# Expert stage of a hybrid trunk: three of eight output sums held in PSUM, one bank for the dot products, and a new order of work on each engine

## The chip, the cores and the metric

The kernel runs on one core of one Trainium2 chip. The metric is the device time of one execution in microseconds (us), taken as the median of several runs; lower is better. A profile is one further execution, recorded by the hardware profiler.

## What is computed

The kernel is one layer of a sequence model on 1024 tokens of width 1024: a mixer of three kinds of attention, and then an expert layer. The change touches the expert layer alone. Cut to what matters:

```python
def peer_block(hb, w_q, keys, u, v):          # hb: (tokens, 1024)
    ...                                       # routing: 8 heads pick 16 of 16384 experts for each token
    idx, g = picked_experts, softmax(best_scores)
    act = gelu(einsum('thkd,td->thk', u[idx], hb))
    return einsum('thk,thkd->td', g * act, v[idx])
x = x + gate2 * peer_ffn(h)
```

For 512 of the 1024 tokens (tiles 4 to 7) the kernel computes this densely: the 16384 experts are taken as 128 chunks of 128; for each chunk it multiplies all of its `u` with all 512 tokens, applies gelu, multiplies by a gate matrix `g` that is zero where an expert wasn't picked, and multiplies by the chunk's `v`. For the other 512 tokens (tiles 0 to 3) the dot products were made in earlier stages, and the expert stage gathers the picked rows of `v` by indirect DMA, scales and adds them.

## The kernel before

The program is a sequence of blocks: projections, attention, routing, a block that builds the gate matrix, and last `experts` (line 2003), which the change edits. Within a block each engine runs its own list of instructions in the written order, and semaphores order the engines among each other. There is no planner: the order on each engine is what the code writes.

`experts` runs 64 stages of two half steps (`c` = 0 and 1), one chunk `n = 2s + c` for each half step. Single float32 precision is had by splitting a number into a high part that TensorE takes exactly and the rest (`uhi`/`ulo`, `vhi`/`vlo`, `whi`/`wlo`, `hi`/`lo` of the tokens), with three matmuls for one product. In stage s:

- TensorE (`pe`): for each half step the 24 matmuls of `dot_products` (128 experts by 512 tokens, 8 slices of the width times 3 parts), then half of `outputs(s - 1)`: four of the eight output sums of the stage before. An output sum is a tile of 128 tokens by 512 columns, and `product` makes it of 6 matmuls. A stage thus has 96 matmuls, all with 512 columns. Two of the eight sums (`held`) stay in PSUM for the whole block; the six others (`y`, two banks in turn) are added into `total` in SBUF by VectorE every stage. TensorE's order is y0, y1, held0, y2 behind the first dot products and y3, y4, held1, y5 behind the second. A y may be overwritten when the sum two before it has been added (`y_added`).
- ScalarE (`act`): rounds `v` to `vhi` (L2202), gelu in place on the dots (L2204), rounds `u` of the next stage to `uhi` (L1515), rounds the weights to `whi` (L2212), and scales 16 half rows of gathered `v` a stage into two banks of PSUM (`products`, L2183).
- VectorE (`dve`): `low_v` (two instructions), `weigh` (dots times g, L2246), `low_u` (two), `low_weights` (to `wlo`), six `add`s of y (L2235), and 16 `add_row`s (L2266), which free the two banks of `products`.
- GpSimd (`pool`): issues 16 indirect DMAs a stage, 8 of gathered rows of `v` and 8 of activations.
- SyncE (`sp`): issues the loads of u, g and v two chunks or more ahead.

PSUM has eight banks: two for dots, two held, two y, two for products. So the dots of a chunk can be made while ScalarE and VectorE still work on those of the chunk before: `dot_products(n)` waits for `low_weights(n - 2)`.

Of the kernel before, what the change touches and what calls it, by code (L numbers as in the profile page):

```python
# [2002 lines left out]
def experts(nc, k, d, hi, lo, total, scratch, acts, sparse, x1, result, stream):  # L2003
# [4 lines left out]
    CH = KEYS  # L2008
    ST = CH // 2
    NY = 2 * NB_TILES  # L2010
    HELD = NY // 4
    ADDED = NY - HELD
    PER = PICKS // ST
    assert PER == RING
    with ExitStack() as ctx:
# [7 lines left out]
        ring = sb("ex_ring", [P, RING, D])  # L2023
        pick = sb("ex_pick", [P, P, NA])
        present = sb("ex_present", [P, 2, PER])
        dots = ps("ex_dots", [P, 2, TBD])
        held = ps("ex_held", [P, HELD, HALF])
        y = ps("ex_y", [P, 2, HALF])
        prod = ps("ex_prod", [P, 2, HALF])
# [4 lines left out]
        gated, result_ready, stored = map(sem, ("ex_gated", "ex_result_ready", "ex_stored"))  # L2034
# [21 lines left out]
        with nc.Block(no_gpsimd_drain=True) as block:  # L2056
            @block.sync
            def _(sp):
                def load_g(n, c):
                    if isinstance(n, int):  # L2060
                        src = scratch[:, :, n].rearrange("b i t -> i b t")
                    else:
                        src = scratch[:, :, bass.ds(n, 1)].rearrange("b i j t -> i b (j t)")
                    sp.dma_start(g[:, c].rearrange("p (b t) -> p b t", b=NB), src).then_inc(g_in[c], 16)

                for c in range(2):
                    sp.wait_ge(stream.ulo_ready, c + 1)
                    stream.load_u(sp, 2 + c, c)
                stream.stores_done(sp)
                for c in range(2):  # L2070
                    load_g(c, c)

                def stage(s, b, first, last):
                    for c in range(2):
                        n = 2 * s + c
                        if not last:
                            sp.wait_ge(ulo_ready, n + 3)
                            stream.load_u(sp, n + 4, c)
                        if not last or n + 2 < CH:
                            sp.wait_ge(weighted, n + 1)  # L2080
                            load_g(n + 2, c)
                            sp.wait_ge(vlo_ready, n + 1)
                            stream.load_v(sp, n + 2, c)

                run(sp, stage)
                for t in range(NT):
                    sp.wait_ge(prod_ready, 2 * (PICKS - RING + t + 1))
                    sp.dma_start(ring[:, t], x1[t * P:(t + 1) * P, :]).then_inc(x1_in[t], 16)
                for t in range(NT):
                    sp.wait_ge(result_ready, t + 1)  # L2090
                    sp.dma_start(result[t * P:(t + 1) * P, :], total[:, t]).then_inc(stored, 16)
                sp.wait_ge(stored, 16 * NT)
# [32 lines left out]
            def _(pe):  # L2125
                def dot_products(n, c, first):
                    pe.wait_ge(uhi_ready, n + 1)
                    if not first:
                        pe.wait_ge(wlo_ready, n - 1)
                    for kk in range(KD):  # L2130
                        for b in (hi, lo):
                            nc.tensor.matmul(dots[:, c], uhi[:, c, kk], b[:, kk], start=kk == 0 and b is hi, stop=False)  # L2132
                    pe.wait_ge(ulo_ready, n + 1)
                    for kk in range(KD):
                        mm = nc.tensor.matmul(dots[:, c], ulo[:, c, kk], hi[:, kk], start=False, stop=kk == KD - 1)  # L2135
                    mm.then_inc(dots_ready, 1)

                def product(dst, b, n, opens, closes):
# [9 lines left out]
                def outputs(s, b, part, opens, closes):  # L2148

                    pe.wait_ge(wlo_ready, 2 * s + 2)  # L2150
                    pe.wait_ge(vlo_ready, 2 * s + 2)
                    for n in range(3 * part, 3 * part + 3):
                        if n == 3 * part + 2:
                            product(held[:, part], b, part, opens, closes).then_inc(held_ready, 1)
                            pe.wait_ge(y_added, ADDED * s + n - 1)
                        elif not opens or n >= 2:
                            pe.wait_ge(y_added, ADDED * s + n - 1)
                        product(y[:, n % 2], b, HELD + n, True, True).then_inc(y_ready, 1)

                def stage(s, b, first, last):  # L2160
                    for c in range(2):
                        dot_products(2 * s + c, c, first and b == 0)
                        if not first or b:
                            outputs(s - 1, 1 - b, c, first, False)

# [5 lines left out]
            def _(act):  # L2171
# [17 lines left out]
                def stage(s, b, first, last):  # L2189
# [30 lines left out]
            def _(dve):  # L2220
# [5 lines left out]
                    dve.wait_ge(dots_ready, n - 1)  # L2226
                    stream.low_u(dve, n, c)

                def add(s, n, first):
                    dst = total[:, NA + (HELD + n) // 2, n % 2 * HALF:(n % 2 + 1) * HALF]  # L2230
                    dve.wait_ge(y_ready, ADDED * s + n + 1)
                    if first:
                        nc.vector.tensor_copy(dst, y[:, n % 2]).then_inc(y_added, 1)
                    else:
                        nc.vector.tensor_tensor(dst, dst, y[:, n % 2], ALU.add).then_inc(y_added, 1)  # L2235

                def low_v(s, b, c):
                    dve.wait_ge(vhi_ready, 2 * s + c + 1)
# [4 lines left out]
                def weigh(s, c):  # L2243
                    dve.wait_ge(g_in[c], 16 * s + 16)
                    dve.wait_ge(gelu_ready, 2 * s + c + 1)
                    nc.vector.scalar_tensor_tensor(dots[:, c], g[:, c], 1.0, dots[:, c], ALU.mult, ALU.mult).then_inc(weighted, 1)  # L2246

                def low_weights(s, b, c):
                    dve.wait_ge(whi_ready, 2 * s + c + 1)
                    low_part(wlo[:, b, c], whi[:, b, c], dots[:, c]).then_inc(wlo_ready, 1)  # L2250

                def weigh_picks(s, b, turn):
                    at = bass.ds(PER * s, PER)
# [15 lines left out]
                def stage(s, b, first, last):  # L2269
# [8 lines left out]

                    def sums(n):
                        if not opening:  # L2280
                            add(s - 1, n, first)

                    for c in range(2):
                        n = 2 * s + c
                        if not first:
                            dve.wait_ge(y_ready, ADDED * s - ADDED)
                        low_v(s, b, c)
                        if first:
                            weigh(s, c)
                            sums(3 * c)  # L2290
                            low_u(n + 2, c)
                            low_weights(s, b, c)
                            sums(3 * c + 1)
# [12 lines left out]
                        rows(c, 3, 5)  # L2306
                        sums(3 * c + 2)
                        rows(c, 5, 8)

                run(dve, stage)  # L2310

                def finish(t):
                    if t in range(NA, NA + HELD // 2):
                        for half in range(2):
                            at = slice(half * HALF, (half + 1) * HALF)
                            last = nc.vector.tensor_tensor(total[:, t, at], held[:, 2 * (t - NA) + half],
                                                           k.gate2[:, at], ALU.mult)
# [7 lines left out]
                weigh_picks(ST - 1, 1, ST // 2 - 1)  # L2325
                for j in range(2 * PER):
                    add_row(ST - 1, j, False)
                    if j % 2 and j // 2 < ADDED:
                        add(ST - 1, j // 2, False)
# [152 lines left out]
```

## Time and profile before

| what | value |
|---|---|
| time, median of 3 runs | 3217.58 us (3215.61 to 3218.89) |
| span of the profiled execution, first to last instruction | 3492.1 us |
| first matmul of the expert block | at 1790.1 us |
| last matmul of the expert block | at 3465.8 us |
| TensorE busy, share of the span | 91% |
| VectorE, ScalarE, GpSimd busy | 70%, 48%, 44% |

The profile gives the span alone; the profiled execution's whole time isn't told, and the span is by itself 274.5 us longer than the median of the runs that weren't profiled. Times within the profile count from the first instruction. A matmul's end in the profile is modelled, and matmuls overlap, so the pitch (from one start to the next) tells the engine's rate and not the duration. The same holds for VectorE and ScalarE, whose instructions start before the one ahead of them has ended.

### The profile page before, as it was taken

The numbers are of one execution on the slowest core, as the hardware profiler recorded it, in microseconds if no ns is written. First come the engines' busy times: TensorE is split into PE (matmuls) and PEld (weight loads), VectorE is DVE, ScalarE is ACT, GpSimd is POOL, SyncE is SP. The second block draws the span as 40 slices with busy tenths as digits, with TensorE's granted clock in tenths as the row PEclk, the third lists the DMA queues.
The fourth block names the chain that finished last, engine by engine and source line by source line (L and its number), as shares of the span: only waits on it lengthen the run. The fifth ranks groups of instructions, "written<-read, shape, count | busy, mean of one in ns | idle before, by whom it ended". The sixth has DMA issues, their size and how long they took to land.

```text
span 3492.1 us, 49503 instructions
## 1 busy us (share of the span) xinstructions
PE 3192.0 (91%) x14956; PEld 2577.3 (74%) x14956; DVE 2453.1 (70%) x5180; ACT 1676.2 (48%) x2260; POOL 1545.0 (44%) x1329
## 2 busy tenths in 40 slices
PE   6999889979999999999989988898998899889986
PEld 3799556768888878888867777676777677777765
DVE  4631555536888886666638888788887787878878
ACT  2210244323333244444436666666666666666655
POOL 2000335134333233333346666566666666666653
PEclk8999789989999999999999999999999999999998
DMA  5610000223323234544567878787777778778877
GB/s 203 211 52 24 16 25 1 79 86 106 111 88 110 81 116 160 208 163 168 199 228 253 273 257 279 246 273 258 265 262 264 249 264 268 257 263 267 270 246 243
DMA packets 325789, 645.32 MB, mean 185 GB/s; under 512 B 169264, under 2 KB 170688, under 8 KB 322752
## 3 DMA queue, kind: packets, MB, share of 16 engines
q1 hardware_dynamic: 233280, 337.63, 29.0%
q0 software_dynamic: 91264, 272.96, 23.2%
q10 hardware_dynamic: 1152, 33.55, 2.3%
q8 instruction: 51, 0.84, 0.1%
q14 instruction: 42, 0.34, 0.0%
HBM read 568.52 MB, written 75.50 MB: 184 GB/s over the span
## 4 chain that ended last, share of the span: by engine, by line
PE 26%; DVE 14%; issue 12%; another core or an unknown queue 5%; ACT 4%; DVEq 1%; ACTq 0%; DMA 0%; SPq 0%
PE ga_dots L1470 8%; DVE total L2266 6%; PE ex_y L2142 5%; PE ex_dots L2132 4%; PE ga_dots L1474 4%; PE gm_prod L1929 3%; DVE total L2235 3%; ACT ex_vhi L2202 2%; PE ex_dots L2135 2%; DVE px_ulo L1520 2%; DVE ex_wlo L2223 1%; DVE ex_vlo L2223 1%; ACT ex_prod L2183 1%; DVE ex_dots L2246 1%
## 5 line engine op out<-in xcount | busy, mean ns | idle before, releaser
L2183 ACT ACTIVATE ex_prod<-ex_ring,ex_present 128x512 f32<-128x512 f32 x1024 | 693.3, 686 | 542.3 <-DVE total L2266 366.9
L2102 POOL DMA_INDIRECT ex_ring<-peer_v_dram,sp_row x512 | 537.6, 1050 | 472.2 <-ACT ex_prod L2183 345.2
L2266 DVE TENSOR_TENSOR total<-total,ex_prod 128x512 f32<-128x512 f32 x1016 | 671.3, 682 | 22.2 <-ACT ex_prod L2183 11.6
L2097 POOL DMA_INDIRECT ex_pick<-act_scratch,sp_place x512 | 492.7, 962 | 177.0 <-issue 156.2
L1460 POOL TENSOR_TENSOR px_ulo<-px_u,px_uhi 128x1024 fp32r<-128x1024 f32 x128 | 310.2, 2426 | 549.6 <-ACT px_uhi L1454 549.4
L2142 PE MATMUL ex_y<-ex_vhi,ex_whi 128*128 128x512 f32 x768 | 321.2, 418 | 150.0 <-DVE total L2235 134.4
L2132 PE MATMUL ex_dots<-h_hi_b,px_uhi 128*128 128x512 f32 x1024 | 421.2, 411 | 4.2 <-PEq L1887 4.1
L2132 PE MATMUL ex_dots<-h_lo_b,px_uhi 128*128 128x512 f32 x1024 | 417.1, 407 | 0.0
L2235 DVE TENSOR_TENSOR total<-total,ex_y 128x512 f32<-128x512 f32 x378 | 258.2, 683 | 210.6 <-remote 163.9
L1987 DVE TENSOR_SCALAR gm_b_hot<-gm_iota,second_T,gate_T 128x128 f32<-128x128 f32 x512 | 258.5, 575 | 169.3 <-PE gm_prod L1929 166.5
L2142 PE MATMUL ex_y<-ex_vhi,ex_wlo 128*128 128x512 f32 x768 | 313.6, 408 | 6.8 <-issue 6.7
L2142 PEld LDWEIGHTS ex_y<-ex_vhi,ex_whi 128*128 128x128 f32 x768 | 147.8, 192 | 228.8 <-DVE total L2235 176.5
L2142 PE MATMUL ex_y<-ex_vlo,ex_whi 128*128 128x512 f32 x768 | 311.9, 406 | 4.3 <-issue 4.2
L2135 PE MATMUL ex_dots<-h_hi_b,px_ulo 128*128 128x512 f32 x1024 | 255.1, 390 | 5.9 <-issue 5.7
L2132 PEld LDWEIGHTS ex_dots<-h_hi_b,px_uhi 128*128 128x128 f32 x1024 | 207.6, 203 | 52.2 <-issue 5.0
L2132 PEld LDWEIGHTS ex_dots<-h_lo_b,px_uhi 128*128 128x128 f32 x1024 | 205.9, 201 | 46.2
L1470 PE MATMUL ga_dots<-h_hi_a,px_uhi 128*128 128x512 f32 x576 | 229.9, 399 | 0.0
L2135 PEld LDWEIGHTS ex_dots<-h_hi_b,px_ulo 128*128 128x128 f32 x1024 | 192.0, 188 | 46.8 <-issue 7.3
L1470 PE MATMUL ga_dots<-h_lo_a,px_uhi 128*128 128x512 f32 x576 | 224.5, 390 | 0.0
L2223 DVE SCALAR_TENSOR_TENSOR ex_vlo<-ex_vhi,px_v 128x512 fp32r<-128x512 f32 x256 | 165.8, 689 | 35.2 <-ACT ex_vhi L2202 25.9
L2142 PEld LDWEIGHTS ex_y<-ex_vhi,ex_wlo 128*128 128x128 f32 x768 | 150.7, 196 | 42.3 <-issue 9.7
L1520 DVE SCALAR_TENSOR_TENSOR px_ulo<-px_uhi,px_u 128x512 fp32r<-128x512 f32 x256 | 164.9, 686 | 18.5 <-ACT px_uhi L1515 18.5
(299 smaller groups left out, 6450.4 us busy)
## 6 DMA issues: line engine op xcount, KB each, us to landing
px_u<-peer_u_dram SPq DMA_DIRECT2D x256, 512.0 KB, 3.6
px_v<-peer_v_dram SPq DMA_DIRECT2D x128, 512.0 KB
gate_scratch<-gm_out ACTq DMA_DIRECT2D x8, 4096.0 KB, 11.9
ex_g<-gate_scratch SPq DMA_DIRECT2D x128, 256.0 KB
act_scratch<-ga_act SPq DMA_DIRECT2D x72, 256.0 KB, 2.1
w_in_raw<-w_ada_dram SPq DMA_DIRECT2D x64, 256.0 KB, 4.1
act_scratch<-ra_act SPq DMA_DIRECT2D x56, 256.0 KB, 2.2
w_ada_half<-w_ada_dram SPq DMA_DIRECT2D x4, 2048.0 KB, 14.0
```

Source lines behind the costliest of these rows:

```text
L1460: eng.tensor_tensor(self.ulo[:, c], self.u[:, c], self.uhi[:, c].bitcast(F32), ALU.subtract).then_inc(self.ulo_ready, 1)
L1470: self.nc.tensor.matmul(self.ps[:, c], self.uhi[:, c, kk], b[:, kk], start=kk == 0 and b is self.hi, stop=False)
L1987: last = nc.vector.tensor_scalar(b_hot[:, g % 2, t], iota[:], second_T[:, token], gate_T[:, token], ALU.is_equal, ALU.mult)
L2097: nc.gpsimd.indirect_dma_start(weights[:, i:i + 1], None, places, bass.IndirectOffsetOnAxis(ap=picks[:, i:i + 1], axis=0)).then_inc(pick_i ...
L2102: nc.gpsimd.indirect_dma_start(ring[:, i], None, rows, bass.IndirectOffsetOnAxis(ap=which[:, RING * s + i:RING * s + i + 1], axis=0)).then ...
L2132: nc.tensor.matmul(dots[:, c], uhi[:, c, kk], b[:, kk], start=kk == 0 and b is hi, stop=False)
L2135: mm = nc.tensor.matmul(dots[:, c], ulo[:, c, kk], hi[:, kk], start=False, stop=kk == KD - 1)
L2142: mm = nc.tensor.matmul(dst, w[:, b, c, t * P:(t + 1) * P], x[:, b, c, half * HALF:(half + 1) * HALF], start=opens and c == 0 and w is whi ...
L2183: nc.scalar.activation(prod[:, h], ring[:, i, h * HALF:(h + 1) * HALF], ACT.Copy, scale=present[:, b, i:i + 1]).then_inc(prod_ready, 1)
L2223: return nc.vector.scalar_tensor_tensor(dst, high.bitcast(F32), -1.0, full, ALU.mult, ALU.add)
L2235: nc.vector.tensor_tensor(dst, dst, y[:, n % 2], ALU.add).then_inc(y_added, 1)
L2266: nc.vector.tensor_tensor(total[:, t, at], total[:, t, at], prod[:, h], ALU.add).then_inc(row_added, 1)
```

## The change

Three sums are held in PSUM and five added; the third bank for held comes from dots, which has one bank now. So `dot_products(n)` waits for `low_weights(n - 1)`. TensorE's order is y0, held0, y1, held1 behind the first dot products and y2, held2, y3, y4 behind the second. With five y a stage the two banks change roles from stage to stage (`(n + b) % 2`), and the fifth add is made by VectorE in the next stage's first half step (`carried`). VectorE and ScalarE begin a half step with the chain gelu, weigh, whi, wlo, and round `u` and then `v` after it. SyncE issues g first, then u, then v.

```diff
-    HELD = NY // 4
+    HELD = 3
     ADDED = NY - HELD
...
-        dots = ps("ex_dots", [P, 2, TBD])
+        dots = ps("ex_dots", [P, TBD])
...
                         n = 2 * s + c
+                        if not last or n + 2 < CH:
+                            sp.wait_ge(weighted, n + 1)
+                            load_g(n + 2, c)
                         if not last:
                             sp.wait_ge(ulo_ready, n + 3)
                             stream.load_u(sp, n + 4, c)
                         if not last or n + 2 < CH:
-                            sp.wait_ge(weighted, n + 1)
-                            load_g(n + 2, c)
                             sp.wait_ge(vlo_ready, n + 1)
                             stream.load_v(sp, n + 2, c)
...
                     pe.wait_ge(uhi_ready, n + 1)
                     if not first:
-                        pe.wait_ge(wlo_ready, n - 1)
+                        pe.wait_ge(wlo_ready, n)
...
-                    for n in range(3 * part, 3 * part + 3):
-                        if n == 3 * part + 2:
-                            product(held[:, part], b, part, opens, closes).then_inc(held_ready, 1)
+                    for n in (range(2, 5) if part else range(2)):
+                        if not opens or n >= 2:
                             pe.wait_ge(y_added, ADDED * s + n - 1)
-                        elif not opens or n >= 2:
-                            pe.wait_ge(y_added, ADDED * s + n - 1)
-                        product(y[:, n % 2], b, HELD + n, True, True).then_inc(y_ready, 1)
+                        product(y[:, (n + b) % 2], b, HELD + n, True, True).then_inc(y_ready, 1)
+                        if n < HELD:
+                            product(held[:, n], b, n, opens, closes).then_inc(held_ready, 1)
...
-                        dot_products(2 * s + c, c, first and b == 0)
+                        dot_products(2 * s + c, c, first and b == 0 and c == 0)
...
                         n = 2 * s + c
+                        act.wait_ge(dots_ready, n + 1)
+                        nc.scalar.activation(dots[:], dots[:], ACT.Gelu).then_inc(gelu_ready, 1)
+                        products(c, 0, 1)
+                        act.wait_ge(weighted, n + 1)
+                        nc.scalar.activation(whi[:, b, c], dots[:], ACT.Copy).then_inc(whi_ready, 1)
+                        products(c, 1, 2)
+                        if not last or n + 2 < CH:
+                            split_u(n + 2, c, s + 1)
+                        products(c, 2, 4)
                         act.wait_ge(v_in[c], 16 * s + 16)
                         if not first:
                             act.wait_ge(y_ready, ADDED * s - ADDED)
                         nc.scalar.activation(vhi[:, b, c], v[:, c], ACT.Copy).then_inc(vhi_ready, 1)
-                        act.wait_ge(dots_ready, n + 1)
-                        nc.scalar.activation(dots[:, c], dots[:, c], ACT.Gelu).then_inc(gelu_ready, 1)
-                        if not first:
-                            products(c, 0, 1)
-                        if not last or n + 2 < CH:
-                            split_u(n + 2, c, s + 1)
-                        if not first:
-                            products(c, 1, 2)
-                        act.wait_ge(weighted, n + 1)
-                        nc.scalar.activation(whi[:, b, c], dots[:, c], ACT.Copy).then_inc(whi_ready, 1)
-                        products(c, 0 if first else 2, 8)
+                        products(c, 4, 8)
...
+                def carried(s, b, first):
+                    if not first:
+                        add(s - 2, b, ADDED - 1, False)
+                    elif b:
+                        nc.vector.memset(total[:, NT - 1, HALF:], 0.0).then_inc(cleared, 1)
+                        dve.wait_ge(cleared, 1)
...
                     for c in range(2):
                         n = 2 * s + c
+                        weigh(s, c)
+                        if c:
+                            sums(1)
+                        else:
+                            carried(s, b, first)
+                        rows(c, 0, 1)
+                        low_weights(s, b, c)
+                        rows(c, 1, 2)
+                        sums(2 * c)
+                        if not last or n + 2 < CH:
+                            low_u(n + 2, c)
+                        rows(c, 2, 4)
+                        if c:
+                            sums(3)
+                        rows(c, 4, 5)
                         if not first:
                             dve.wait_ge(y_ready, ADDED * s - ADDED)
                         low_v(s, b, c)
-                        if first:
-                            weigh(s, c)
-                            sums(3 * c)
-                            low_u(n + 2, c)
-                            low_weights(s, b, c)
-                            sums(3 * c + 1)
-                            sums(3 * c + 2)
-                            rows(c, 0, 8)
-                            continue
-                        weigh(s, c)
-                        sums(3 * c)
-                        rows(c, 0, 1)
-                        if not last or n + 2 < CH:
-                            low_u(n + 2, c)
-                        rows(c, 1, 2)
-                        low_weights(s, b, c)
-                        rows(c, 2, 3)
-                        sums(3 * c + 1)
-                        rows(c, 3, 5)
-                        sums(3 * c + 2)
                         rows(c, 5, 8)
```

After the last stage VectorE makes the carried add and five more in between the last rows, and the last multiplication by `gate2` takes three sums from PSUM in place of two.

## Rows read from the trace of the kernel before

**Rows 1.** The page's first lines: span, and each engine's busy us (share), instructions.

```profile
span 3492.1 us, 49503 instructions
PE 3192.0 (91%) x14956; PEld 2577.3 (74%) x14956; DVE 2453.1 (70%) x5180; ACT 1676.2 (48%) x2260; POOL 1545.0 (44%) x1329
```

**Rows 2.** Windows by stage: busy us (instructions) of each engine, clock, DMA.

```profile
core 0: us, PE busy (x) PEld busy (x) DVE busy (x) ACT busy (x) POOL busy (x), PEclk, DMA share, GB/s
...
1300.00:1780.00 480.00, 480.00 (x2613) 415.59 (x2612) 311.89 (x540) 229.73 (x197) 163.22 (x68) 1.00 0.48 173
1850.00:3440.00 1590.00, 1432.61 (x5886) 1133.95 (x5885) 1288.43 (x2147) 1008.10 (x1473) 988.74 (x983) 0.96 0.79 262
```

**Rows 3.** Tiles ex_dots and ex_y: ns min/median/max, first and last start.

```profile
L2132 PE MATMUL ex_dots<-h_hi_b,px_uhi x1024: 387/389/766, 1790.1 to 3443.3; 128*128 128x512 f32 x171
...
L2142 PE MATMUL ex_y<-ex_vhi,ex_wlo x768: 387/389/632, 1810.1 to 3465.8; 128*128 128x512 f32 x192
```

**Rows 4.** Timeline: sixteen matmuls in a row that wait for nothing, first and last.

```profile
2410.58 0.39 PE L2132 MATMUL ex_dots<-h_hi_b,px_uhi 128*128 128x512 f32 x1
...
2413.98 0.39 PE L2132 MATMUL ex_dots<-h_lo_b,px_uhi 128*128 128x512 f32 x1
```

**Rows 5.** Waits in 1850:3440: engine and line, releaser: us, times, longest.

```profile
PEld ex_y L2142 <- DVE total L2235: 173.7, 98, 5.2
DVE total L2235 <- remote: 163.9, 51, 5.0
PE ex_y L2142 <- DVE total L2235: 132.6, 88, 4.7
```

**Rows 6.** Timeline: the last matmul of a y5, and VectorE's add of it.

```profile
2563.46 0.40 PE L2142 MATMUL ex_y<-ex_vhi,ex_wlo 128*128 128x512 f32 x1
...
2571.83 0.69 DVE L2235 TENSOR_TENSOR total<-total,ex_y 128x512 f32<-128x512 f32 x1 [4.38 <-PE ex_y L2142]
```

**Rows 7.** Timeline of VectorE: weigh, add, row; the next half step's weigh.

```profile
2549.96 0.69 DVE L2246 SCALAR_TENSOR_TENSOR ex_dots<-ex_g,ex_dots 128x512 f32<-128x512 f32 x1
2550.56 0.68 DVE L2235 TENSOR_TENSOR total<-total,ex_y 128x512 f32<-128x512 f32 x1
2551.16 0.68 DVE L2266 TENSOR_TENSOR total<-total,ex_prod 128x512 f32<-128x512 f32 x1
...
2560.78 0.69 DVE L2246 SCALAR_TENSOR_TENSOR ex_dots<-ex_g,ex_dots 128x512 f32<-128x512 f32 x1
```

**Rows 8.** Timeline near the end: dots' last eight matmuls, gelu, weigh, whi.

```profile
3443.72 1.98 PE L2135 MATMUL ex_dots<-h_hi_b,px_ulo 128*128 128x512 f32 x8
...
3445.73 0.58 ACT L2204 ACTIVATE ex_dots<-ex_dots 128x512 f32<-128x512 f32 x1 [1.26 <-PE ex_dots L2135]
...
3446.41 0.70 DVE L2246 SCALAR_TENSOR_TENSOR ex_dots<-ex_g,ex_dots 128x512 f32<-128x512 f32 x1 [0.55 <-ACT ex_dots L2204]
...
3447.45 0.59 ACT L2212 ACTIVATE ex_whi<-ex_dots 128x512 fp32r<-128x512 f32 x1
```

**Rows 9.** Timeline near the end: an add of y, and matmuls that waited for it.

```profile
3456.79 0.68 DVE L2235 TENSOR_TENSOR total<-total,ex_y 128x512 f32<-128x512 f32 x1
...
3457.52 0.50 PE L2142 MATMUL ex_y<-ex_vhi,ex_whi 128*128 128x512 f32 x1 [1.87 <-DVE total L2235]
...
3457.86 0.39 PE L2142 MATMUL ex_y<-ex_vlo,ex_whi 128*128 128x512 f32 x1
```

**Rows 10.** Lines in 1850:3440: GpSimd's indirect DMAs, count, busy us, mean ns.

```profile
L2102 POOL DMA_INDIRECT ex_ring<-peer_v_dram,sp_row x492 | 518.7, 1054 | 451.4 <-ACT ex_prod L2183 327.7 <-issue 123.7
L2097 POOL DMA_INDIRECT ex_pick<-act_scratch,sp_place x491 | 471.5, 960 | 150.1 <-issue 150.1
```

**Rows 11.** Timeline of the block's opening: the first three dot products, weigh.

```profile
1790.10 0.77 PE L2132 MATMUL ex_dots<-h_hi_b,px_uhi 128*128 128x512 f32 x1 [4.10 <-PEq L1887]
1790.66 0.63 PE L2132 MATMUL ex_dots<-h_lo_b,px_uhi 128*128 128x512 f32 x1
1791.09 0.63 PE L2132 MATMUL ex_dots<-h_hi_b,px_uhi 128*128 128x512 f32 x1
...
1795.53 1.64 SPq L2064 DMA_DIRECT2D ex_g<-gate_scratch  x2
...
1796.60 1.98 PE L2135 MATMUL ex_dots<-h_hi_b,px_ulo 128*128 128x512 f32 x8
...
1798.41 0.39 PE L2132 MATMUL ex_dots<-h_hi_b,px_uhi 128*128 128x512 f32 x1
...
1801.51 0.70 DVE L2246 SCALAR_TENSOR_TENSOR ex_dots<-ex_g,ex_dots 128x512 f32<-128x512 f32 x1 [2.28 <-DMA ex_g<-gate_scratch]
...
1804.14 0.47 PE L2132 MATMUL ex_dots<-h_hi_b,px_uhi 128*128 128x512 f32 x1
```

More of the change, by code:

```diff
@@ L2033, in experts @@
         x1_in = [sem(f"ex_x1_in{i}") for i in range(RING)]
-        gated, result_ready, stored = map(sem, ("ex_gated", "ex_result_ready", "ex_stored"))
+        gated, result_ready, stored, cleared = map(sem, ("ex_gated", "ex_result_ready", "ex_stored", "ex_cleared"))
         vhi_ready, vlo_ready, dots_ready, gelu_ready, weighted, whi_ready, wlo_ready, \
@@ L2128, in dot_products @@
                     if not first:
-                        pe.wait_ge(wlo_ready, n - 1)
+                        pe.wait_ge(wlo_ready, n)
                     for kk in range(KD):
                         for b in (hi, lo):
-                            nc.tensor.matmul(dots[:, c], uhi[:, c, kk], b[:, kk], start=kk == 0 and b is hi, stop=False)
+                            nc.tensor.matmul(dots[:], uhi[:, c, kk], b[:, kk], start=kk == 0 and b is hi, stop=False)
                     pe.wait_ge(ulo_ready, n + 1)
                     for kk in range(KD):
-                        mm = nc.tensor.matmul(dots[:, c], ulo[:, c, kk], hi[:, kk], start=False, stop=kk == KD - 1)
+                        mm = nc.tensor.matmul(dots[:], ulo[:, c, kk], hi[:, kk], start=False, stop=kk == KD - 1)
                     mm.then_inc(dots_ready, 1)
@@ L2227, in low_u, with add @@
                     stream.low_u(dve, n, c)
-                def add(s, n, first):
-                    dst = total[:, NA + (HELD + n) // 2, n % 2 * HALF:(n % 2 + 1) * HALF]
+                def add(s, b, n, first):
+                    dst = total[:, NA + (HELD + n) // 2, (HELD + n) % 2 * HALF:((HELD + n) % 2 + 1) * HALF]
                     dve.wait_ge(y_ready, ADDED * s + n + 1)
                     if first:
-                        nc.vector.tensor_copy(dst, y[:, n % 2]).then_inc(y_added, 1)
+                        nc.vector.tensor_copy(dst, y[:, (n + b) % 2]).then_inc(y_added, 1)
                     else:
-                        nc.vector.tensor_tensor(dst, dst, y[:, n % 2], ALU.add).then_inc(y_added, 1)
+                        nc.vector.tensor_tensor(dst, dst, y[:, (n + b) % 2], ALU.add).then_inc(y_added, 1)
+                def carried(s, b, first):
[4 more added lines that the diff above has]
+                        dve.wait_ge(cleared, 1)
                 def low_v(s, b, c):
@@ L2245, in weigh @@
                     dve.wait_ge(gelu_ready, 2 * s + c + 1)
-                    nc.vector.scalar_tensor_tensor(dots[:, c], g[:, c], 1.0, dots[:, c], ALU.mult, ALU.mult).then_inc(weighted, 1)
+                    nc.vector.scalar_tensor_tensor(dots[:], g[:, c], 1.0, dots[:], ALU.mult, ALU.mult).then_inc(weighted, 1)
                 def low_weights(s, b, c):
                     dve.wait_ge(whi_ready, 2 * s + c + 1)
-                    low_part(wlo[:, b, c], whi[:, b, c], dots[:, c]).then_inc(wlo_ready, 1)
+                    low_part(wlo[:, b, c], whi[:, b, c], dots[:]).then_inc(wlo_ready, 1)
                 def weigh_picks(s, b, turn):
@@ L2280, in sums @@
                         if not opening:
-                            add(s - 1, n, first)
+                            add(s - 1, 1 - b, n, first)
                     for c in range(2):
                         n = 2 * s + c
+                        weigh(s, c)
[13 more added lines that the diff above has]
+                        rows(c, 4, 5)
                         if not first:
@@ L2312, in finish @@
                 def finish(t):
-                    if t in range(NA, NA + HELD // 2):
+                    if 0 <= 2 * (t - NA) < HELD:
                         for half in range(2):
-                            at = slice(half * HALF, (half + 1) * HALF)
-                            last = nc.vector.tensor_tensor(total[:, t, at], held[:, 2 * (t - NA) + half],
-                                                           k.gate2[:, at], ALU.mult)
+                            at, group = slice(half * HALF, (half + 1) * HALF), 2 * (t - NA) + half
+                            source = held[:, group] if group < HELD else total[:, t, at]
+                            last = nc.vector.tensor_tensor(total[:, t, at], source, k.gate2[:, at], ALU.mult)
                     else:
@@ L2327, in _ @@
                     add_row(ST - 1, j, False)
+                    if j == 0:
+                        carried(ST, 0, False)
                     if j % 2 and j // 2 < ADDED:
-                        add(ST - 1, j // 2, False)
+                        add(ST - 1, 1, j // 2, False)
                 dve.wait_ge(row_added, 2 * PICKS)
```

## Prediction

> **What bounds the kernel now.** I read the spans and busy shares first [rows 1]: TensorE is busy for 91% of the span, VectorE for 70%, so the question is where TensorE still waits. The windows by stage [rows 2] show that it doesn't before the expert block: in 1300 to 1780 us it is busy throughout, at a granted clock of 1.00. In the expert block it is at 90%, and the block is half the kernel. Its first matmul starts at 1790.1 us and its last at 3465.8 [rows 3]. The code has 64 stages of 96 matmuls, 6144 in all, so in the profiled execution a stage takes 26.2 us. Matmuls that wait for nothing start every 3.40 / 15 = 0.2267 us [rows 4], which makes 21.76 us a stage and 1392.8 us for the block. So 283 us of the profiled block are waits.
>
> The view of waits [rows 5] says that TensorE waits for VectorE's adds of y (98 and 88 times) and VectorE's adds wait for something that the profile can't name (51 times). One such case [rows 6]: the last matmul of a y5 ends, as modelled, at 2563.86, yet the add starts at 2571.83, after 4.38 us of idling. Nothing in between is shown that could hold it for 7.97 us. In the profiled execution TensorE's results are released late, and everybody waits for everybody.
>
> Are these waits there in the timed runs? The profiled span is 274.5 us longer than their median, so a sum can't be made against it as it stands. I count from the other side. Outside the block's matmuls the profile has 1790.1 us before and 3492.1 - 3465.8 = 26.3 us after. 3217.6 - 1790.1 - 26.3 leaves 1401.2 us for the 6144 matmuls, 0.2281 us each: 8.4 us over the pitch in the whole block. If the rest of the kernel takes as long without the profiler, a timed stage is 21.76 us and at most 0.13 more, TensorE never waits for long, and there is nearly nothing to win for a change that leaves the 96 matmuls alone. This is the choice on which the forecast rests.
>
> A second loop is close behind. VectorE's instructions start 0.60 us apart, and from one weigh to the next it took 10.82 us in a half step in which it waited only for ScalarE [rows 7]: 21.64 us a stage, 0.12 under TensorE's.
>
> **The change part by part.** Times below count from the modelled end of a half step's dot products.
>
> One add fewer: VectorE goes from 34 to 33 large instructions a stage, 0.60 us less. VectorE isn't what sets the stage, so I count it as worth little: at most the 8.4 us, at least nothing; I take 2.
>
> The new order of sums: in the second half step y4 needs the bank of y2, so the add of y2 must be done. TensorE reaches y4 after y2, held2 and y3, 18 matmuls: 19 pitches after the start of the last dot matmul, 4.31 - 0.39 = 3.92 us after its end. The add can't be earlier than this chain: gelu starts 0.03 after the dots' end and takes 0.58, weigh starts 0.10 after gelu [rows 8]; then VectorE's list is weigh, add of y1, row, wlo, row, add of y2, five steps of 0.60 [rows 7], the add takes 0.68, and a waiting matmul starts 0.05 after an add's end [rows 9]. 0.03 + 0.58 + 0.10 + 3.00 + 0.68 + 0.05 = 4.44 us. TensorE waits 0.52 us. The matmul behind one that waited starts 0.34 after it and not 0.23 [rows 9], so 0.11 more: 0.63 us a stage, in 63 stages 39.7 us. No cover can hide it, since the chain starts from TensorE's own dots. Bounds: without the three hops and the 0.11 it is 0.34 (21 us); with one wait of 0.24 us for a product ahead of it, 0.87 (55 us).
>
> The same chain for y3 and, by way of the carried add, y1: only one step of 0.60, 2.04 us, and TensorE asks after 12 matmuls, at 2.56. Covered by 0.52 us; if VectorE starts later than that, these wait too.
>
> One bank for dots: the next dots need wlo. 0.71 + 3 x 0.60 + 0.68 + 0.05 = 3.24 us, with whi (0.59) on ScalarE beside VectorE's add and row [rows 8]. TensorE has 24 matmuls of output sums in between and asks at 25 pitches - 0.39 = 5.28. Covered, by 2.04 us; cost nothing. The Trainium skill (Perfetto Trace Analysis, Optimizing Tensor Performance) says that independent matmul groups should rotate through PSUM banks so that the evacuation of one overlaps the next, which speaks against this edit. By that alone each of 128 chunks would show its 3.2 us, some 400 us; here the outputs of the stage before lie in between, and no row shows that rule's loss in the steady part.
>
> In the opening that cover is missing: there are no outputs yet. Now dots 0, 1, 2 run through, and dots 2 start at 1804.14 [rows 11]. After the change dots 1 wait for the first wlo: weigh at 1801.51, when g lands, + 0.70 + 0.03 + 0.59 + 0.03 + 0.68 + 0.05 gives 1803.59; they end 5.60 later at 1809.19; the same chain with gelu, 2.79, gives 1811.98. That is 7.8 us late and nothing behind gives it back. Bounds: if g is there in time, 2 x 2.79 = 5.6; if the pauses lower TensorE's clock, as the 4.10 us pause ahead of 1790.10 did (13 pitches of 0.43, the 1.2 GHz level), 2.6 more: 10.4.
>
> v rounded late: the low part of the second chunk's v is done 13 steps of 0.60 after weigh, at about 9.4 us, and TensorE wants it at the next dots' end, 11.4. Covered by 2 us. ScalarE's list is the same work in another order: eight products, two roundings, gelu and whi in 10.9 us; VectorE's half step has 10.82 now, 10.2 of it steps, so 33 steps and the same 1.2 us of waits make some 21.0 us a stage for the two together, under TensorE's 22.4. Cost nothing.
>
> Loads: SyncE issues g for two chunks ahead first, then u, then v, each behind the work that frees the buffer, in the order in which VectorE does it, so none queues behind another's wait. v is asked for latest, some 18 us ahead of its use; the g load at 1795.53, issued among others, was used 5.98 us later [rows 11]. Cost nothing. GpSimd's list is unchanged: 8 x (1.05 + 0.25) + 8 x (0.96 + 0.31) = 20.6 us a stage [rows 10], still under the stage. The tail has six adds before and after; nothing.
>
> Sum: 3217.6 + 39.7 + 7.8 - 2 = 3263 us.
>
> **The rivals.** Faster: the rest of the kernel is shorter without the profiler too, so the timed stage of before holds waits like those of [rows 5], and a VectorE list of one add less, with the carried add out of the way, takes them off. A stage of after is 22.39 us in either case. It decides where the rest is over 46 us shorter; at 70 us the time is 3193. For it: nobody tells where the 274.5 us went. Against it: [rows 2] shows nothing to shorten in 1300 to 1780. Chance 0.20.
>
> No change: the rest is 39 to 52 us shorter, and the wait at y4 takes the place of one of equal length: 3217. Or matmuls start closer together without the profiler: a stage of after is 77 pitches + 4.94, and before is then held by VectorE's loop at 21.64; they meet at a pitch of 0.217, and the opening leaves about 3223. The Trainium skill (TensorE: Matmul & The Clock Gate, Back-to-back issue gap) gives N/2.4 + 2.5 ns, 215.8 for 512 columns; the trace disagrees, with 226.7 where nothing waits. Chance 0.16 for both.
>
> Much slower: the single bank's cover goes, because ScalarE or VectorE come late to gelu and weigh. It begins where they are over 2.04 us late; each us past that, once a stage, costs 63 us. 3 us late gives 3263 + 63 x 0.96 = 3323. For it: late releases as in [rows 6]. Against it: the two engines have 1.4 us a stage to spare. Chance 0.08.
>
> **How the numbers follow.** The forecast of 3263 has 0.56; its own range, with all bounds, is 3217.6 + 21 + 5.6 - 8.4 = 3236 to 3217.6 + 55 + 10.4 = 3283. A measurement of this kernel can tell about 0.2%, 6.4 us. Faster has 0.20, same 0.16, slower 0.56 + 0.08 = 0.64. For 8 in 10 the range takes in no change and the near half of faster: 3204 to 3283.
>
> **What would show it.** In the profile after, at the first matmul of the fifth y of a stage: a pause that ends with the add of y2, at a start 4.4 us after the dots' end. Ahead of the second and third dot products of the block: pauses that end with wlo. 320 adds (or first copies) from y in place of 384. If the stage is shorter than before in the timed runs, the count from the outside is wrong; if pauses stand ahead of later dot products, the cover is. The profiled span may move otherwise than the time, since its late releases are no part of the sum.

## The result and the profile after

The changed kernel takes 3264.23 us (median of 4 runs, 3261.83 to 3269.62). The kernel before, run beside it, takes 3216.6 us (4 runs, 3215.4 to 3218.89). The ratio is 1.0149, 95% interval 1.0135 to 1.0163: slower by 47.6 us. The forecast was 3263.

The page's first lines of the changed kernel, to be held against [rows 1], and under them the windows, against [rows 2] (columns as there):

```profile
span 3260.1 us, 49323 instructions
...
PE 3101.2 (95%) x14956; PEld 2539.0 (78%) x14956; DVE 2409.0 (74%) x5118; ACT 1673.7 (51%) x2260; POOL 1535.7 (47%) x1329
```

```profile
1300.00:1780.00 480.00, 479.15 (x2603) 414.41 (x2602) 306.13 (x531) 229.69 (x198) 160.67 (x67) 1.00 0.49 176
1850.00:3200.00 1350.00, 1331.56 (x5797) 1082.83 (x5796) 1227.83 (x2054) 989.46 (x1448) 965.51 (x968) 1.00 0.92 305
```

A first surprise: this span is 232 us shorter than the one shown of before, though the kernel is slower. It is 4 us under the median, where before's was 274.5 over. So these two profiles can't be subtracted; the late releases of [rows 5, 6] are absent here. The waits of the expert block say so too. The rows that answer to [rows 5] are these (us in total, times, longest), with nothing left that is "remote":

```profile
DVE ex_dots L2252 <- ACT ex_dots L2200: 86.9, 120, 1.0
PEld ex_y L2143 <- DVE total L2234: 44.2, 61, 0.8
...
PE ex_y L2143 <- DVE total L2234: 18.4, 61, 0.4
```

One wait of TensorE is left, 61 times in 1850 to 3200, at most 0.4 us (0.8 for the weight load ahead of the matmul), and it ends with an add. VectorE waits 0.7 us each half step for gelu (86.9 us in 120 waits): it has time to spare. Where TensorE's wait stands shows in the timeline of one second half step (start, duration, engine, line):

```profile
2337.21 1.98 PE L2136 MATMUL ex_dots<-h_hi_b,px_ulo 128*128 128x512 f32 x8
...
2339.22 0.58 ACT L2200 ACTIVATE ex_dots<-ex_dots 128x512 f32<-128x512 f32 x1 [0.73 <-PE ex_dots L2136]
...
2339.84 0.70 DVE L2252 SCALAR_TENSOR_TENSOR ex_dots<-ex_g,ex_dots 128x512 f32<-128x512 f32 x1 [0.62 <-ACT ex_dots L2200]
...
2342.83 0.68 DVE L2234 TENSOR_TENSOR total<-total,ex_y 128x512 f32<-128x512 f32 x1
...
2342.88 0.39 PE L2143 MATMUL ex_y<-ex_vhi,ex_wlo 128*128 128x512 f32 x1
2343.57 0.50 PE L2143 MATMUL ex_y<-ex_vhi,ex_whi 128*128 128x512 f32 x1 [0.30 <-DVE total L2234]
2343.90 0.40 PE L2143 MATMUL ex_y<-ex_vlo,ex_whi 128*128 128x512 f32 x1
...
2365.92 0.50 PE L2143 MATMUL ex_y<-ex_vhi,ex_whi 128*128 128x512 f32 x1 [0.30 <-DVE total L2234]
```

The dots end at 2339.19, weigh starts at 2339.84, the add of y2 five steps later, and ends at 2343.51; y4's first matmul starts at 2343.57, 4.38 us after the dots' end. It would have started 0.23 after its predecessor, at 2343.11. The pause is 0.69 - 0.23 = 0.46 us, the next matmul comes 0.34 behind in place of 0.23, and the same matmul of the next stage is 22.35 us later. Over the 60 stages from the fourth on, the starts of the matmuls give 22.36 us a stage.

The opening, to be held against [rows 11]:

```profile
1783.26 0.77 PE L2133 MATMUL ex_dots<-h_hi_b,px_uhi 128*128 128x512 f32 x1 [4.11 <-PEq L1887]
...
1794.62 0.70 DVE L2252 SCALAR_TENSOR_TENSOR ex_dots<-ex_g,ex_dots 128x512 f32<-128x512 f32 x1 [9.01 <-DMA ex_g<-gate_scratch]
...
1796.82 0.77 PE L2133 MATMUL ex_dots<-h_hi_b,px_uhi 128*128 128x512 f32 x1 [4.94 <-DVE ex_wlo L2222]
1797.38 0.63 PE L2133 MATMUL ex_dots<-h_lo_b,px_uhi 128*128 128x512 f32 x1
1797.81 0.63 PE L2133 MATMUL ex_dots<-h_hi_b,px_uhi 128*128 128x512 f32 x1
...
1806.79 0.77 PE L2133 MATMUL ex_dots<-h_hi_b,px_uhi 128*128 128x512 f32 x1 [2.92 <-DVE ex_wlo L2222]
...
1813.83 0.39 PE L2143 MATMUL ex_y<-ex_vhi,ex_whi 128*128 128x512 f32 x1
...
1830.82 0.39 PE L2133 MATMUL ex_dots<-h_hi_b,px_uhi 128*128 128x512 f32 x1
```

Two pauses, each until wlo is done, and behind each some matmuls that start 0.43 apart and not 0.23: TensorE's clock is at its 1.2 GHz level there (granted clock 0.50 in 1796.82 to 1799.50 and in 1807.00 to 1809.80, 1.00 in 1800 to 1803). From the block's first matmul to the first output sum it takes 30.57 us, to the third stage (1830.82) 47.56.

One more wait stands in the last stage, for the low part of v:

```profile
3219.41 0.60 PE L2143 MATMUL ex_y<-ex_vhi,ex_whi 128*128 128x512 f32 x1 [2.07 <-DVE ex_vlo L2222]
```

### The profile page after: what moved, and what is told of

Read it like the earlier page. It is cut to its first block, busy times and chain, and to the rows that moved or that the text cites. A ratio compares the mean times of both kernels' runs of the same rounds, so it can differ in the third digit from the quotient of the medians.

```text
span 3260.1 us, 49323 instructions
## 1 busy us (share of the span) xinstructions
PE 3101.2 (95%) x14956; PEld 2539.0 (78%) x14956; DVE 2409.0 (74%) x5118; ACT 1673.7 (51%) x2260; POOL 1535.7 (47%) x1329
## 4 chain that ended last, share of the span: by engine, by line
PE 51%; DVE 5%; issue 3%; ACT 1%; DMA 1%; DVEq 0%; ACTq 0%; SPq 0%
PE ex_dots L2133 14%; PE ex_y L2143 9%; PE ga_dots L1470 8%; PE ex_dots L2136 7%; PE ex_held L2143 5%; PE ga_dots L1474 4%; PE gm_prod L1929 4%; DVE total L2234 3%; DVE total L2272 1%; ACT ex_dots L2200 1%; DVE ex_wlo L2222 0%; DMA act_scratch<-ga_act 0%; DVE total L2320 0%; DMA ex_g<-gate_scratch 0%; DVE ex_dots L2252 0%
## 5 line engine op out<-in xcount | busy, mean ns | idle before, releaser
L2133 PE MATMUL ex_dots<-h_hi_b,px_uhi 128*128 128x512 f32 x1024 | 402.3, 393 | 12.0 <-DVE ex_wlo L2222 7.9
L2133 PE MATMUL ex_dots<-h_lo_b,px_uhi 128*128 128x512 f32 x1024 | 401.5, 392 | 0.0
L2143 PE MATMUL ex_y<-ex_vhi,ex_whi 128*128 128x512 f32 x640 | 256.6, 401 | 21.3 <-DVE total L2234 18.8
L2143 PE MATMUL ex_y<-ex_vlo,ex_whi 128*128 128x512 f32 x640 | 250.0, 391 | 0.0
L2143 PE MATMUL ex_y<-ex_vhi,ex_wlo 128*128 128x512 f32 x640 | 249.9, 390 | 0.0
L2133 PEld LDWEIGHTS ex_dots<-h_hi_b,px_uhi 128*128 128x128 f32 x1024 | 194.4, 190 | 54.1 <-issue 13.2
L2234 DVE TENSOR_TENSOR total<-total,ex_y 128x512 f32<-128x512 f32 x316 | 214.3, 678 | 1.2 <-PE ex_y L2143 1.2
L1470 PE MATMUL ra_dots<-h_hi_a,px_uhi 128*128 128x512 f32 x448 | 175.7, 392 | 0.0
L2143 PEld LDWEIGHTS ex_y<-ex_vhi,ex_whi 128*128 128x128 f32 x640 | 120.2, 188 | 71.1 <-DVE total L2234 45.0
L1470 PE MATMUL ra_dots<-h_lo_a,px_uhi 128*128 128x512 f32 x448 | 174.4, 389 | 0.0
```

Source lines behind the costliest of these rows:

```text
L1470: self.nc.tensor.matmul(self.ps[:, c], self.uhi[:, c, kk], b[:, kk], start=kk == 0 and b is self.hi, stop=False)
L2133: nc.tensor.matmul(dots[:], uhi[:, c, kk], b[:, kk], start=kk == 0 and b is hi, stop=False)
L2143: mm = nc.tensor.matmul(dst, w[:, b, c, t * P:(t + 1) * P], x[:, b, c, half * HALF:(half + 1) * HALF], start=opens and c == 0 and w is whi ...
L2234: nc.vector.tensor_tensor(dst, dst, y[:, (n + b) % 2], ALU.add).then_inc(y_added, 1)
```

## The experiments

**before_again.** The kernel before, unchanged.

> The kernel before, unchanged, profiled once more. Theory (the late releases of TensorE's results in the first profile belong to that one execution, and the timed runs have none): this time the span is about 3215 us, a stage of the expert block takes 21.8 us, and the waits of TensorE for VectorE's adds of y, 98 and 88 of them before, all but vanish. Rival (the late releases belong to this kernel whenever it is profiled): the span is near 3490 us again and the waits stand.

Measured: 3217.39 us (one run), span 3215.6. The page's first line, the only wait of TensorE in 1850 to 3200, the opening, and two starts in the steady part (one stage apart):

```profile
span 3215.6 us, 49503 instructions
```

```profile
PE ex_y L2142 <- DVE total L2235: 2.1, 2, 1.8
```

```profile
1785.27 0.76 PE L2132 MATMUL ex_dots<-h_hi_b,px_uhi 128*128 128x512 f32 x1 [4.09 <-PEq L1887]
...
1804.81 0.39 PE L2142 MATMUL ex_y<-ex_vhi,ex_whi 128*128 128x512 f32 x1
...
1823.64 0.50 PE L2142 MATMUL ex_y<-ex_vhi,ex_whi 128*128 128x512 f32 x1 [3.02 <-DVE total L2233]
...
1825.13 0.40 PE L2132 MATMUL ex_dots<-h_hi_b,px_uhi 128*128 128x512 f32 x1
...
2340.86 1.98 PE L2135 MATMUL ex_dots<-h_hi_b,px_ulo 128*128 128x512 f32 x8
...
2362.62 1.98 PE L2135 MATMUL ex_dots<-h_hi_b,px_ulo 128*128 128x512 f32 x8
```

A stage takes 21.76 us, 96 x 0.2267: TensorE waits for nothing in the steady part. The late releases belong to the one execution that was profiled first. This trace is the one to subtract. From the block's first matmul to its last it has 1403.84 us, the changed kernel 1448.51: 44.7 us more; the rest of the two spans is 1811.8 and 1811.6. To the start of the third stage the changed kernel takes 47.56 - 39.86 = 7.7 us longer; in the third stage 0.1 less; in the 60 that follow 60 x 0.60 = 36.0 longer; in the last stage with the tail 1.1.

**early_add.** Changed kernel, VectorE's second half step:

```
                         if c:
                             sums(1)
+                            sums(2)
...
-                        sums(2 * c)
+                        if not c:
+                            sums(0)
```

> The changed kernel, with one edit: in the second half step VectorE takes the add of y2 directly behind the add of y1, three steps earlier. Theory (the pause ahead of y4 is what the change costs in the steady part, 0.574 us a stage): the add's chain ends at about 2.6 us after the dots' end and TensorE asks at 3.9, so the pause goes, a stage takes 21.8 us and the time falls by some 36 us to about 3228. Rival (the single bank for dots, or VectorE's and ScalarE's lists, hold the stage at 22.36 and the pause only shows it): it is again at 3264, with the pause elsewhere.

Measured: 3228.57 us; ratio to before 1.0032 (1.0021 to 1.0043). The timeline of its VectorE and TensorE:

```profile
2338.51 1.98 PE L2136 MATMUL ex_dots<-h_hi_b,px_ulo 128*128 128x512 f32 x8
...
2352.01 0.70 DVE L2252 SCALAR_TENSOR_TENSOR ex_dots<-ex_g,ex_dots 128x512 f32<-128x512 f32 x1 [0.62 <-ACT ex_dots L2200]
2352.62 1.28 DVE L2234 TENSOR_TENSOR total<-total,ex_y 128x512 f32<-128x512 f32 x2
...
2360.27 1.98 PE L2136 MATMUL ex_dots<-h_hi_b,px_ulo 128*128 128x512 f32 x8
```

Both adds now follow weigh, the pause at y4 is gone (in 1850 to 3190 the view of waits has none of TensorE's for an add), and a stage takes 21.76 us again. The steady loss was this one wait: neither the single bank nor either list holds the stage at 22.36.

**late_add.** Changed kernel, the same add two steps later than it stands there:

```
-                        sums(2 * c)
+                        if not c:
+                            sums(0)
                         if not last or n + 2 < CH:
                             low_u(n + 2, c)
+                        if c:
+                            sums(2)
```

> The changed kernel, with the add of y2 placed later: behind the two rounding instructions of low_u, 2 steps of 0.60 us. Theory (the add's chain decides, with nothing to spare): each stage is 1.2 us longer, 63 x 1.2 = 76 us, about 3340. Rival (the lists hold the stage, the add's place does not): still about 3264.

Measured: 3339.11 us, ratio 1.0377 (1.0355 to 1.04). The add of y2, and y4's first matmul in this stage and the next:

```profile
2350.82 0.68 DVE L2234 TENSOR_TENSOR total<-total,ex_y 128x512 f32<-128x512 f32 x1
...
2351.55 0.50 PE L2143 MATMUL ex_y<-ex_vhi,ex_whi 128*128 128x512 f32 x1 [1.51 <-DVE total L2234]
...
2375.13 0.50 PE L2143 MATMUL ex_y<-ex_vhi,ex_whi 128*128 128x512 f32 x1 [1.51 <-DVE total L2234]
```

A stage is 23.58 us between these two, 1.2 us more for an add 1.2 us later: once the cover is gone, the price is one to one.

**before_one_bank.** The kernel before, with the single bank alone (gelu, weigh, whi and wlo take it too, and chunk 1's dots now wait as well; those lines are left out):

```
-        dots = ps("ex_dots", [P, 2, TBD])
+        dots = ps("ex_dots", [P, TBD])
...
-                        pe.wait_ge(wlo_ready, n - 1)
+                        pe.wait_ge(wlo_ready, n)
...
```

> The kernel before, with one edit of the change alone: one bank for dots in place of two, so that dots n wait for the low part of the weights of chunk n-1. In the old order of VectorE's list that low part comes 6 steps behind the weigh's start, about 5.0 us after the dots' end, and TensorE asks at 5.28. Theory (the bank is covered by the output sums in between and costs only in the opening, where dots 1 and 2 wait, each for a chain longer than in the changed kernel by two adds): the steady stage stays at 21.8 us, the time is about 3217 + 12 = 3229. Rival (independent matmul groups must rotate through banks; the missing rotation costs in each chunk): at least 0.3 us for each of 128 chunks, so 3255 or more.

Measured: 3235.98 us, ratio 1.0062 (1.0043 to 1.0081), 17 us over before, between the two expectations' bounds and nearer to the theory. The starts of the opening's three dot products, and two starts one stage apart:

```profile
1783.70 0.77 PE L2132 MATMUL ex_dots<-h_hi_b,px_uhi 128*128 128x512 f32 x1 [4.11 <-PEq L1887]
...
1797.71 0.77 PE L2132 MATMUL ex_dots<-h_hi_b,px_uhi 128*128 128x512 f32 x1 [5.45 <-DVE ex_wlo L2223]
...
1809.82 0.47 PE L2132 MATMUL ex_dots<-h_hi_b,px_uhi 128*128 128x512 f32 x1 [3.72 <-DVE ex_wlo L2223]
...
2342.34 1.98 PE L2135 MATMUL ex_dots<-h_hi_b,px_ulo 128*128 128x512 f32 x8
...
2364.20 1.98 PE L2135 MATMUL ex_dots<-h_hi_b,px_ulo 128*128 128x512 f32 x8
```

The opening costs 10.3 us to the third stage. A steady stage takes 21.86 to 21.87 and not 21.76: 0.05 us for each chunk, 6.4 us over 60 stages. It is lost behind the first matmul of each dot product:

```profile
2337.78 0.68 DVE L2223 SCALAR_TENSOR_TENSOR ex_wlo<-ex_whi,ex_dots 128x512 fp32r<-128x512 f32 x1
...
2338.66 0.42 PE L2132 MATMUL ex_dots<-h_hi_b,px_uhi 128*128 128x512 f32 x1
2338.92 0.39 PE L2132 MATMUL ex_dots<-h_lo_b,px_uhi 128*128 128x512 f32 x1
```

wlo ends 0.20 us ahead of the first matmul, which still starts on time. But that matmul's weight load waits for wlo too: in the changed kernel it starts 0.22 us ahead of the matmul, here 0.08. The second matmul then starts 0.26 after the first and not 0.23, and a few behind it lose the rest. So in the old order of VectorE's list the single bank has no margin left; in the changed order, with wlo three steps earlier, wlo ends 2.1 to 2.7 us ahead. The Trainium skill (Perfetto Trace Analysis, Optimizing Tensor Performance) asks for matmul groups that rotate through banks. What this run charges for not rotating is 0.05 us a chunk where other work lies in between, and 5.45 and 3.72 us where none does.

**opening_bank.** Changed kernel, with chunk 1's dots in the idle second bank of y (`bank(n)` takes the place of `dots[:]` where they are made, weighed and rounded, and chunk 1's dots wait for nothing; those lines are left out):

```
+        def bank(n):
+            return y[:, 1] if isinstance(n, int) and n == 1 else dots[:]
...
-                        pe.wait_ge(wlo_ready, n)
+                        pe.wait_ge(wlo_ready, 1 if isinstance(n, int) and n == 2 else n)
...
```

> The changed kernel, with the dots of chunk 1 alone put into the second bank of y, which is free until the second stage, so that dots 1 wait for nothing and dots 2 for the weights of chunk 0, as in the kernel before. Theory (the single bank costs only where no output sums lie between two dot products, in the opening): the pauses of 4.94 and 2.92 us and the half clock behind them go, 11.0 us; up to 3.4 us of it can come back as the waits for VectorE's first copies of y which the kernel before has in its second stage. So 3253 to 3257. Rival (the opening costs little, the rest is spread over the stages): 3262 to 3264.

Measured: 3258.99 us (3255.05 to 3259.53), ratio 1.0131 (1.0116 to 1.0147): the median lies 2 us above the expected stretch. Runs of one kernel scatter by more than that, so the traces decide: the block takes 1439.68 us, 8.8 less than the changed kernel's, all of it ahead of the third stage, and a stage keeps its 22.36. The two pauses are gone, but v's late rounding now makes TensorE wait once for the first output sum. The one wait for it ahead of 1850 us:

```profile
PE ex_y L2146 <- DVE ex_vlo L2225: 1.8, 1, 1.8
```

**v_early.** Changed kernel, with `vhi` ahead of gelu on ScalarE and `low_v` ahead of weigh on VectorE (the lines of VectorE, without the wait that moves along):

```
+                        low_v(s, b, c)
                         weigh(s, c)
...
                         rows(c, 4, 5)
-                        low_v(s, b, c)
                         rows(c, 5, 8)
```

> The changed kernel with both roundings of v moved back to the start of the half step, as in the kernel before. Theory (v late is covered in every stage but the last, where the outputs follow the last dots without a stage in between): the steady stage stays at 22.36 us, the one wait of 2.1 us for the low part of v in the last stage goes with the half clock behind it, and the time is 3260 to 3262. Rival (the late place keeps gelu and weigh on time): the roundings push weigh back, by up to 0.6 us, and each 0.1 us costs 6.3 us: up to 3300.

Measured: 3269.62 us (3268.95 to 3274.79), ratio 1.0163 (1.0147 to 1.0179). My expectation of no change in the steady part fell. The timeline of a second half step, and y4's start in it and one stage on:

```profile
2346.78 1.29 DVE L2221 SCALAR_TENSOR_TENSOR ex_vlo<-ex_vhi,px_v 128x512 fp32r<-128x512 f32 x2 [0.22 <-ACT ex_vhi L2202]
...
2347.61 0.58 ACT L2204 ACTIVATE ex_dots<-ex_dots 128x512 f32<-128x512 f32 x1 [0.86 <-PE ex_dots L2136]
...
2348.30 0.70 DVE L2251 SCALAR_TENSOR_TENSOR ex_dots<-ex_g,ex_dots 128x512 f32<-128x512 f32 x1 [0.22 <-ACT ex_dots L2204]
...
2352.03 0.50 PE L2143 MATMUL ex_y<-ex_vhi,ex_whi 128*128 128x512 f32 x1 [0.37 <-DVE total L2233]
...
2374.49 0.50 PE L2143 MATMUL ex_y<-ex_vhi,ex_whi 128*128 128x512 f32 x1 [0.37 <-DVE total L2233]
```

Gelu ends at 2348.19 and weigh starts 0.10 later; in the changed kernel it was 2339.80 and 0.03. These two figures hold in all 116 middle chunks. VectorE is idle ahead of weigh in both kernels, so it isn't late work. The traces show where the 0.07 goes. Weigh needs g and gelu. In v_early VectorE waits for gelu in an instruction of its own (EVENT_SEMAPHORE, which the timeline leaves out): it starts 0.035 us after gelu's end, and weigh 0.066 behind it. In the changed kernel, early_add and late_add there is no such instruction, and weigh itself waits for gelu. The kernels in which `low_v` stands directly ahead of weigh all have it, before's too. No run moves that wait by itself. The 0.07 goes straight into the pause at y4, 0.04 more is lost in small delays of the matmuls behind it and of the next dots, and over 60 stages a stage takes 22.47 us. Weigh is pushed back, as the rival said, but by 0.07 us and not by up to 0.6, and not because the roundings end late. The 2.1 us wait for the low part of v in the last stage does go, but a wait of 1.8 us for an add takes its place.

**both.** early_add and opening_bank together.

> The changed kernel with both edits: the add of y2 directly behind that of y1, and the dots of chunk 1 in the second bank of y. Theory: the two parts add up, 3228.6 - 11.0 + 3.4 at most, so 3218 to 3221, level with the kernel before, since TensorE's 96 matmuls a stage are what is left in both and one add fewer on VectorE buys nothing. Rival (VectorE's list still counts somewhere): under 3210.

Measured: 3219.22 us, ratio 1.0007 (0.9998 to 1.0016); the block takes 1402.57 us.

**best.** These two edits and v_early's.

> All three edits on the changed kernel: the add of y2 early, the dots of chunk 1 in the second bank of y, v rounded at the start of the half step. Theory: as with the first two, less the wait for v in the last stage, which with the early add is 3.4 us: 3214 to 3218, at most 0.1% under the kernel before. Rival (the early roundings push weigh back): no loss here up to 1.3 us, as the early add leaves that much; beyond it, 6.3 us for each 0.1 us.

Measured: 3216.59 us, ratio 1.0002 (0.9993 to 1.0011); the block takes 1401.73 us. With the add early, the 0.07 of v_early is covered. Neither kernel beats before: with the change's wait in the steady part undone, a stage is at TensorE's 21.76 us, as before was, though VectorE has one add fewer in each.

## Why the prediction was right

Its choice, to count the block from outside the profiled execution, held: the second profile of before shows 21.76 us a stage and no wait for adds in the steady part. So the rival by which before held waits that the change could take off fell. So did the one by which matmuls start closer together without the profiler: in before_again the pitch is 226.7 ns too, 21.76 / 96, and that execution, profiled, took 3217.39 us, among the 11 runs of before beside it (3212.79 to 3223.91). The N/2.4 + 2.5 ns from the Trainium skill (TensorE: Matmul & The Clock Gate, Back-to-back issue gap) are given there for a single matmul by itself; for a stream of weight loads and matmuls, as here, the same section has about 131 ns at 512 columns. The trace agrees with neither. Much slower didn't come: gelu and weigh keep their distance in every middle half step, and no dots behind the opening wait for wlo. The 320 adds or first copies of y that were named as a sign are there (316 and 4).

The wait at y4 was forecast at 0.63 us a stage and measured 0.60. Two errors cancel in part: the hop from gelu to weigh is 0.03 and not 0.10, since that term came from a kernel in which the wait for gelu stands in an instruction of its own [rows 8], and the four matmuls behind the pair that waited start 0.231 to 0.233 apart, 0.02 in all that the sum didn't have. early_add and late_add show that it is this chain that sets the stage.

The opening was forecast at 7.8 us and measured 7.7, and that agreement is luck. The pauses and the half clock behind both of them cost 30.57 - 19.54 = 11.0, over the upper bound of 10.4. The forecast took the half clock into that bound alone, with 2.6; the matmuls behind the two pauses lose 3.1. And "nothing behind gives it back" was wrong. Before's second stage waits 3.4 us for VectorE's first copies of y, above all 3.02 at 1823.64, and the delay of 11 us hides these waits. The 7.7 is also one execution's figure: early_add has the same opening and took 32.21 us to the first output sum and not 30.57, since behind its first pause 14 pitches and not 6 are at the half clock.

The credit of 2 us for one add fewer is 0: a stage of `both` has one add fewer than one of before and takes the same 21.76 us.

"v rounded late: cost nothing" was wrong in two places, of opposite sign. Against v_early, it shortens the chain by 0.07 and a stage by 0.11, which saves 6.5 us over the 60 steady stages (22.47 against 22.36); and in the last stage, where no stage of dots follows, TensorE waits 2.1 us for it, and the last stage with the tail is 1.1 us longer than before's. "The single bank costs nothing" in the steady part holds in the changed order of VectorE's list alone.

Sum: 7.7 - 0.1 + 36.0 + 1.1 = 44.7 us in the block, against a forecast of 45.5 and a difference of the medians of 47.6. The 3 us between block and medians lie in which executions were profiled: these two took 3261.83 and 3217.39, 44.4 us apart, and the first was the fastest of the changed kernel's four. That the forecast comes so close is luck in part: 63 waits at 0.60 make some 38 us, 2 less than its 39.7, and the credit of 2 that wasn't there makes up for it.

## What to carry to other kernels

Where one engine is saturated and a change leaves its work alone, the change can win no more than what that engine still loses (here 11 of the block's 1404 us). Follow each buffer from the event that frees it to the moment it is asked for, and compare the two in steps of the engine's list. When that margin is negative, each step that the freeing instruction is moved later costs one step a stage; here an add that stands three steps later than it could cost 36 us. Look at the loop's first and last rounds by themselves: the work that covers a single bank or a late rounding isn't there yet, or any more.

## What the hardware showed that was not expected

One profiled execution of the same program can be far from its timed runs: before's spans were 3492.1 and 3215.6 us in two profiles, with the timed runs near the second. The sign of it was in the first one, in adds that wait for something "remote" [rows 5] and in an add that starts 7.97 us after a result is there [rows 6].

Pauses of 2.92 us did not all act alike on the clock. In the changed kernel the matmuls behind that pause start 0.42 to 0.56 us apart at once; in early_add, after a pause of the same 2.92 us, six gaps of 0.23 to 0.31 come first and then eight of 0.41 to 0.43. The granted clock says the same: 0.50 in the changed kernel from 1807.00 to 1809.80, and in early_add 1.00 from 1811.00 to 1812.30 and 0.50 from 1812.50 to 1815.70. That the clock falls around such a pause is seen in both; the length of the pause alone doesn't say when.

The same instruction, waiting for the same two things, started 0.10 us after gelu's end in v_early and 0.03 after it in the changed kernel, in all 116 middle chunks of each; in v_early the wait for gelu stands in an instruction of its own.
